# Two norms of a transformer block placed otherwise among the weight slots, and the heads' steps two eighths of a slot later

### What is the reference?

```python
def rmsnorm(x, g):
    y = x * lax.rsqrt(jnp.mean(x * x, axis=-1, keepdims=True) + EPS)
    return y * g

def swiglu(x, w_in, w_out):
    gate, up = jnp.split(x @ w_in, 2, axis=-1)
    return (jax.nn.silu(gate) * up) @ w_out

def mixer(xn, w_in, conv_w, conv_b, gate_i_bias, gate_f_bias, head_gain, w_out):
    bg, cg, hc, q, k, v, o, ig, fg = jnp.split(xn @ w_in, split_points, axis=-1)
    u = depthwise_conv(cg * hc)                      # three taps
    y_conv = bg * (u + conv_b)
    li, lf = ig + gate_i_bias, log_sigmoid(fg + gate_f_bias)
    h = mlstm(q, k, v, li[0], lf[0]) + flip(mlstm(flip(q), flip(k), flip(v), flip(li[1]), flip(lf[1])))
    h = h * lax.rsqrt(jnp.mean(h * h, axis=-1, keepdims=True) + EPS) * head_gain
    return jnp.concatenate([y_conv, sigmoid(o) * h], axis=-1) @ w_out

def first_block(x, ...):
    x = x + 0.5 * rmsnorm(swiglu(rmsnorm(x, g1), w1_in, w1_out), g2)
    x = x + rmsnorm(mixer(rmsnorm(x, g3), ...), g4)
    x = x + 0.5 * rmsnorm(swiglu(rmsnorm(x, g5), w2_in, w2_out), g6)
    return x
```

### Which lines change?

In the mixer the sums and the spread of its norm stand one eighth sooner in the second half of the second slot, and the 24 columns of the second block's modulation (`ada`) are dealt out otherwise. On VectorE the third slot's weights are split after q and k have left PSUM, not between the norm's variance and its spread; the gates' sums along the tokens come before the modulation, and the rest of their chain behind it. All steps of the heads stand two eighths later. In the second feed-forward the sums and the spread run in the third slot, not in the second, and the fourth slot's weights are split ahead of the third's.

```diff
-         (0, "cg", {0: [("rows", 2)], 4: [("S", 0, 0, 0), ("S", 0, 0, 1)], 5: [("S", 0, 0, 2), ("S", 0, 0, 3), ("cols",)], 6: [("prep", 0, 0, 0)],
-                    7: [("vt", 0, 0), ("vt", 0, 1), ("prep", 0, 0, 1), ("weigh", 0, 0, 0)]}),
-         (0, "o", {0: [("weigh", 0, 0, 1)], 2: [("mm", 0, 0, 0), ("div", 0, 0, 0)], 3: [("S", 0, 1, 0)],
-                   4: [("mm", 0, 0, 1), ("S", 0, 1, 1), ("div", 0, 0, 1)], 5: [("S", 0, 1, 2), ("prep", 0, 1, 0)], 6: [("S", 0, 1, 3)],
-                   7: [("prep", 0, 1, 1), ("weigh", 0, 1, 0)]}),
+         (0, "cg", {0: [("rows", 2)], 6: [("S", 0, 0, 0), ("S", 0, 0, 1)], 7: [("S", 0, 0, 2), ("S", 0, 0, 3), ("cols",)]}),
+         (0, "o", {0: [("prep", 0, 0, 0)], 1: [("vt", 0, 0), ("vt", 0, 1), ("prep", 0, 0, 1), ("weigh", 0, 0, 0)], 2: [("weigh", 0, 0, 1)], 4: [("mm", 0, 0, 0), ("div", 0, 0, 0)], 5: [("S", 0, 1, 0)], 6: [("mm", 0, 0, 1), ("S", 0, 1, 1), ("div", 0, 0, 1)], 7: [("S", 0, 1, 2), ("prep", 0, 1, 0)]}),
...
-V_STEPS = {1: [("sums",)], 3: [("ada", 0), ("spread",), ("ada", 1)], 4: [("ada", 2), ("ada", 3)], 5: [("ada", 4), ("ada", 5)]}
+V_STEPS = {0: [("sums",)], 2: [("spread",), ("ada", 0)], 3: [("ada", 1), ("ada", 2)], 4: [("ada", 3), ("ada", 4)], 5: [("ada", 5)]}
...
-        AHEAD = {S_MIX + 1: 1, S_F2I + 1: 2}
+        AHEAD = {S_MIX + 1: 1, S_F2I + 1: 2, S_F2I + 3: 3}
+        OWN = S_MIX + 1, S_F2I + 1
...
-            return (xh, xl) if n in AHEAD else (wh[n % 2], wl[n % 2])
+            return (xh, xl) if n in OWN else (wh[n % 2], wl[n % 2])
...
# ScalarE, feed-forward
+                    if initial and f:
+                        act.wait_ge(slot_used, base_in)
+                        hi_ahead(base_in + 3)
+                        hi(base_in + 2)
+                        for k in range(4):
+                            gained_x(f, k)
                     if initial:
                         root(stage)
...
# VectorE, feed-forward
+                    if f:
+                        lo_ahead(base_in + 3)
+                        lo(base_in + 2)
+                        inverse(stage, 4)
...
# VectorE, mixer
                 elif kind == "spread":
                     inverse(2, 5)
-                    lo(S_MIX + 2)
                     dve.wait_ge(rb_done, NORM[2] + 1)
...
-                    if n:
-                        lo(S_MIX + n + 2)
-                    else:
+                    lo(S_MIX + n + 2)
+                    if n == 0:
+                        mixer_step("rows", 1)
                         mixer_step("ada")
-                        mixer_step("rows", 1)
+                        mixer_step("rows", 3)
...
# TensorE, second feed-forward
                     for j in range(4, KD):
-                        if j == 5:
+                        half_slot(base_in + 1, 1, j, 2)
+
+                    def sums_and_spread(j):
+                        if j == 0:
                             pe.wait_ge(acc_step, ACC[4] + 2)
                             next_sums(1, 4)
-                        elif j == 7:
+                        elif j == 2:
                             spread(stage, 4)
-                        half_slot(base_in + 1, 1, j, 2)
+
+                    in_slot(base_in + 2, 0, 0, (ah, al), steps=sums_and_spread)
+                    pe.wait_ge(hid_ready, NFO + 1)
+                    in_slot(base_in + 3, 0, 2, (ah, al))
```

More of the change, by code:

```diff
@@ L71 @@
          (0, "v", {}),
[4 rows of a table removed]
-                   7: [("prep", 0, 1, 1), ("weigh", 0, 1, 0)]}),
-         (1, "qk", {0: [("weigh", 0, 1, 1)], 2: [("mm", 0, 1, 0), ("div", 0, 1, 0)], 3: [("prep", 1, 0, 0)], 4: [("mm", 0, 1, 1), ("div", 0, 1, 1)],
[6 rows of a table removed]
-         (0, "bg", {0: [("prep", 1, 1, 1), ("weigh", 1, 1, 0)], 1: [("weigh", 1, 1, 1)], 4: [("mm", 1, 1, 0), ("div", 1, 1, 0)],
[3 rows of a table removed]
+         (0, "cg", {0: [("rows", 2)], 6: [("S", 0, 0, 0), ("S", 0, 0, 1)], 7: [("S", 0, 0, 2), ("S", 0, 0, 3), ("cols",)]}),
+         (0, "o", {0: [("prep", 0, 0, 0)], 1: [("vt", 0, 0), ("vt", 0, 1), ("prep", 0, 0, 1), ("weigh", 0, 0, 0)], 2: [("weigh", 0, 0, 1)], 4: [("mm", 0, 0, 0), ("div", 0, 0, 0)], 5: [("S", 0, 1, 0)], 6: [("mm", 0, 0, 1), ("S", 0, 1, 1), ("div", 0, 0, 1)], 7: [("S", 0, 1, 2), ("prep", 0, 1, 0)]}),
+         (1, "qk", {0: [("S", 0, 1, 3)], 1: [("prep", 0, 1, 1), ("weigh", 0, 1, 0)], 2: [("weigh", 0, 1, 1)], 4: [("mm", 0, 1, 0), ("div", 0, 1, 0)], 5: [("prep", 1, 0, 0)], 6: [("mm", 0, 1, 1), ("div", 0, 1, 1)], 7: [("hn", 0, 0)]}),
+         (1, "v", {0: [("hn", 0, 1)], 2: [("hx", 0, 0), ("hx", 0, 1)]}),
+         (0, "hc", {0: [("S", 1, 0, 0), ("S", 1, 0, 1)], 1: [("S", 1, 0, 2), ("hy", 0, 0)], 2: [("S", 1, 0, 3), ("hy", 0, 1), ("prep", 1, 0, 1), ("weigh", 1, 0, 0), ("weigh", 1, 0, 1)], 3: [("hz", 0, 0), ("hz", 0, 1)], 4: [("vt", 1, 0), ("vt", 1, 1)], 6: [("mm", 1, 0, 0), ("S", 1, 1, 0), ("div", 1, 0, 0)], 7: [("S", 1, 1, 1), ("prep", 1, 1, 0)]}),
+         (0, "bg", {0: [("mm", 1, 0, 1), ("S", 1, 1, 2), ("div", 1, 0, 1)], 1: [("S", 1, 1, 3)], 2: [("prep", 1, 1, 1), ("weigh", 1, 1, 0)], 3: [("weigh", 1, 1, 1)], 6: [("mm", 1, 1, 0), ("div", 1, 1, 0)], 7: [("conv", 0)]}),
+         (1, "o", {0: [("mm", 1, 1, 1), ("div", 1, 1, 1), ("hn", 1, 0)], 1: [("hn", 1, 1)], 4: [("hx", 1, 0), ("hx", 1, 1)]}),
+         (1, "cg", {0: [("hy", 1, 0)], 1: [("hy", 1, 1)], 2: [("hz", 1, 0)], 3: [("hz", 1, 1)], 4: [("split", 0)], 6: [("split", 1)]}),
          (1, "hc", {}),
          (1, "bg", {0: [("conv", 1)]})]
-V_STEPS = {1: [("sums",)], 3: [("ada", 0), ("spread",), ("ada", 1)], 4: [("ada", 2), ("ada", 3)], 5: [("ada", 4), ("ada", 5)]}
+V_STEPS = {0: [("sums",)], 2: [("spread",), ("ada", 0)], 3: [("ada", 1), ("ada", 2)], 4: [("ada", 3), ("ada", 4)], 5: [("ada", 5)]}
 WORK = {}
@@ L782, in hi_ahead @@
                 act.wait_ge(raw_full[n % 2], landed[n])
-                nc.scalar.activation(xh[:], raw[n % 2][:], ACT.Copy).then_inc(ahead_hi, 1)
+                nc.scalar.activation(weights(n)[0][:], raw[n % 2][:], ACT.Copy).then_inc(ahead_hi, 1)
             def squares(stage, ready, banks=False):
@@ L920, in ffn, with plain @@
                 last = first_pair + SEVEN[f] - 1
-                def plain(i, after=True):
+                def plain(i):
                     initial = isinstance(i, int) and i == 0
-                    if after and (f or not initial):
-                        hi(base_in + 2, i)
+                    if initial and f:
[4 more added lines that the diff above has]
+                            gained_x(f, k)
                     if initial:
                         root(stage)
-                    if initial and not f:
-                        hi(base_in + 3)
-                        for k in range(3, KD):
+                        if not f:
+                            hi(base_in + 3)
+                        for k in range(4 if f else 3, KD):
                             gained_x(f, k)
@@ L934, in plain @@
                     nc.scalar.activation(sg, gt, ACT.Silu).then_inc(silu_done, 1)
-                    if after and (f or not initial):
-                        hi(base_in + 3, i)
                 def high(k, i, n):
@@ L1010, in ffn @@
                 plain(0)
[L1011 to L1016, removed]
                 moving_sum(sh[:, 0, :, :], "S1")
@@ L1019, in ffn @@
                 moving_sum(sh[:, 1, :, :], "S3")
-                plain(PLAIN[f] - 1, after=False)
+                plain(PLAIN[f] - 1)
                 act.wait_ge(slot_used, base_out - 1)
@@ L1415, in lo_ahead @@
                 dve.wait_ge(ahead_hi, AHEAD[n])
-                nc.vector.tensor_tensor(xl[:], raw[n % 2][:], xh[:].bitcast(fp32), ALU.subtract)
+                high, low = weights(n)
+                nc.vector.tensor_tensor(low[:], raw[n % 2][:], high[:].bitcast(fp32), ALU.subtract)
             def inverse(stage, bank):
@@ L1626, in plain_hidden, with plain @@
                     nc.vector.tensor_tensor(hid[:, bass.ds(i * 2, 2), :], sg, ps[:, 2:4, :], ALU.mult).then_inc(hid_ready, 1)
-                def plain(i):
-                    initial = isinstance(i, int) and i == 0
-                    if initial and not f:
+                def plain():
+                    if f:
+                        lo_ahead(base_in + 3)
+                        lo(base_in + 2)
                         inverse(stage, 4)
-                    lo(base_in + (2 if f or not initial else 3), i)
-                    if initial and f:
+                    else:
                         inverse(stage, 4)
[L1636 to L1642, removed]
+                        lo(base_in + 3)
+                    dve.wait_ge(rb_done, NORM[stage] + 1)
+                    chain.link(nc.vector.tensor_copy(rstd[:], ps[:, 4, :]))
+                    scaled_gate(0)
+                    plain_hidden(0)
                 def low(k, i, n):
@@ L1742, in pair @@
                         hidden(i, par, 1)
[L1744 to L1747, removed]
+                plain()
```

(14 more changed lines are left out.)

### Where does the old version spend its time?

One profiled execution on the slowest core, in us unless ns is written; L12 is line 12 of the kernel. 1 busy time (PEld: TensorE's weight loads), 2 busy tenths in 40 slices (PEclk: granted clock), 3 DMA queues, 4 the chain that ended last, 5 costly groups with the idle time before them and its releaser, 6 DMA issues.

```text
span 1544.2 us, 23031 instructions
## 1 busy us (share of the span) xinstructions
PE 1517.8 (98%) x8917; PEld 1336.6 (87%) x8917; DVE 1017.1 (66%) x1209; ACT 715.6 (46%) x1045; POOL 54.2 (4%) x101
## 2 busy tenths in 40 slices
PE   8999999999899999999999998999999999999998
PEld 7999998889788889899999887788888888888887
DVE  5988886667676647888885325678888765432243
ACT  6544553226565326644443224566666543312134
POOL 1000000002100002000000001000000000000001
PEclk9999999999999999999999999999999999999999
DMA  5233326752322231233334232232222132332321
GB/s 194 83 110 109 109 78 242 234 172 65 93 85 73 82 109 55 87 106 106 97 98 137 81 109 55 55 83 55 70 66 81 55 109 82 109 109 82 109 82 55
DMA packets 134909, 153.23 MB, mean 99 GB/s; under 512 B 3600, under 2 KB 123532, under 8 KB 134844
## 3 DMA queue, kind: packets, MB, share of 16 engines
q1 hardware_dynamic: 131584, 137.38, 28.5%
q0 software_dynamic: 3024, 14.88, 2.9%
q10 hardware_dynamic: 236, 0.06, 0.0%
HBM read 150.08 MB, written 2.23 MB: 99 GB/s over the span
## 4 chain that ended last, share of the span: by engine, by line
PE 94%; DVE 3%; ACT 1%; issue 1%; POOL 0%; DMA 0%; DVEq 0%; ACTq 0%
PE ps L2294 21%; PE ps L2296 21%; PE ps L2295 21%; PE ps L2493 16%; PE ps L2498 8%; PE ps L2764 1%; PE ps L2655 1%; PE ps L2774 1%; PE ps L2747 1%; PE ps L2773 1%; PE ps L2746 1%; PE ps L2375 0%; ACT wh L778 0%; POOL xT L749 0%; DVE wl L1411 0%
## 5 line engine op out<-in xcount | busy, mean ns | idle before, releaser
L2294 PE MATMUL ps<-ah,wh 128*128 128x512 f32 (+1 forms) x1344 | 515.4, 384 | 4.7 <-DVE hid L1620 1.4
L2296 PE MATMUL ps<-ah,wl 128*128 128x512 f32 (+1 forms) x1344 | 504.1, 375 | 0.0
L2295 PE MATMUL ps<-al,wh 128*128 128x512 f32 (+1 forms) x1344 | 503.2, 374 | 0.0
L2294 PEld LDWEIGHTS ps<-ah,wh 128*128 128x128 f32 x1344 | 254.1, 189 | 49.6 <-issue 2.0
L2296 PEld LDWEIGHTS ps<-ah,wl 128*128 128x128 f32 x1344 | 253.0, 188 | 46.0
L2295 PEld LDWEIGHTS ps<-al,wh 128*128 128x128 f32 x1344 | 253.7, 189 | 41.4
L1411 DVE TENSOR_TENSOR wl<-raw,wh 128x2048 fp32r<-128x2048 f32 x53 | 121.4, 2290 | 164.5 <-ACT wh L778 164.1
L778 ACT ACTIVATE wh<-raw 128x2048 fp32r<-128x2048 f32 x54 | 103.2, 1911 | 207.9 <-PE ps L2296 204.2
L2493 PE MATMUL ps<-al,wh 128*128 128x256 f32 x576 | 141.3, 283 | 0.0
L2493 PE MATMUL ps<-ah,wh 128*128 128x256 f32 x576 | 141.3, 283 | 0.0
L2493 PEld LDWEIGHTS ps<-al,wh 128*128 128x128 f32 x576 | 110.6, 192 | 0.1
(11 more groups left out here) (394 smaller groups left out, 2407.9 us busy)
## 6 DMA issues: line engine op xcount, KB each, us to landing
raw<-in_w_ffn_in SPq DMA_DIRECT2D x74, 512.0 KB, 3.6
raw<-in_w_ffn_out SPq DMA_DIRECT2D x22, 1024.0 KB, 5.0
raw<-in_w_in SPq DMA_DIRECT2D x36, 512.0 KB, 4.9
raw<-in_w_in SPq DMA_DIRECT2D x14, 1024.0 KB, 5.6
ada_raw<-in_w_ada POOLq DMA_DIRECT2D x8, 1536.0 KB, 7.1
raw<-in_w_mix_in SPq DMA_DIRECT2D x10, 1024.0 KB, 5.3
raw<-in_w_ffn_in SPq DMA_DIRECT2D x7, 1024.0 KB, 5.4
raw<-in_w_mix_out SPq DMA_DIRECT2D x4, 1024.0 KB, 4.9
```

The lines of the kernel that those rows point to most:

```text
L2294: nc.tensor.matmul(bank, w[0], m[0], start=start, stop=False, skip_group_check=shared)
L2295: nc.tensor.matmul(bank, w[0], m[1], start=False, stop=False, skip_group_check=shared)
L2296: return nc.tensor.matmul(bank, w[1], m[0], start=False, stop=stop, skip_group_check=shared)
```

### What were the times without the change?

| | |
|---|---|
| time, median of 3 | 1547.92 us (1545.93 to 1550.2) |
| profiled execution | 1545.92 us, span 1544.2 us |
| TensorE matmul busy | 1517.8 us (98%) |
| VectorE busy | 1017.1 us (66%) |
| ScalarE busy | 715.6 us (46%) |
| GpSimd busy | 54.2 us (4%) |
| granted TensorE clock, mean | 0.996 |
| DMA | 153.23 MB, mean 99 GB/s |
| chain that ended last | PE 94%, DVE 3%, ACT 1% |

### Faster or slower?

New time over old: 1.002, so close to no change.

The kernel after took 1550.34 us (median, 1549.0 to 1551.71) against 1547.2 us before (1544.66 to 1550.2): ratio 1.002, 95% interval 1.0011 to 1.0029. It is slower by 3.1 us, where 6.1 us less were forecast: a small loss; the interval lies clear of 1, though the two ranges touch. The profiled execution took 1549.84 us with a span of 1548.2 us, 4.0 us more than before.

The account below looks back on a forecast made before the run. TensorE, 98% busy, was taken to set the time, so only its waits and clock could give. Mixer 3.7 + 1.8 - 1.3 - 0.5 = 3.7 us plus second feed-forward 2.4 us: 6.1 us saved, 1541.8 us, range 1539.0 to 1545.5 us.

Parts of the forecast that it names:

- the first score product: Mixer, heads' first score product: asked for some 2.8 us later, ql about 0.8 us sooner, so its 3.7 us wait goes.
- the 1.8 us of half clock there: Mixer, stretch of the wait on ql: granted clock of 0.92 costs 1.8 us, counted as saved.
- the modulation, now behind two scans: Mixer, before the third slot: modulation ends near 404.2 us, TensorE needs its bank at about 402.9, so waits some 1.3 us.
- 0.5 us for all that the later place of the heads' steps costs: Mixer: first head's preparation slips behind the evacuation of cg; 0.5 us loss allowed for its product.
- the second feed-forward would give 2.4 us: Second feed-forward: with sums and spread inside the third slot, waits for root and scaled gate go, saving 2.4 us.
- the strongest way to the other side: Mixer heads: eight products each wait 0.8 us for E and weighing, clock falls 1.8 us more: 1550.0 us; slower, chance 0.04.

### Why was the prediction wrong?

The main cause: every step of the heads was moved two eighths of a slot later, but the other work in VectorE's and ScalarE's queues was not. The split of the next slot's weights, 1.90 us of ScalarE for the high part and 2.29 us of VectorE for the low part, stayed at the fourth eighth, and the evacuations and the sigmoid at the slot's end. The heads' steps passed behind them, and TensorE waits for the heads' steps: four waits behind splits came to 6.1 us. With the steps alone put back the kernel took 1541.83 us and not 1550.34 us, and with the splits moved along by the same two eighths it took 1542.26 us: 8.1 of the 8.5 us are the places of the splits against the steps. In the traces 6.8 and 7.6 us of these are there when TensorE starts the sums of the second feed-forward; the rest comes in the norm behind it, described below. How much is VectorE's part and how much ScalarE's was not told apart, as both were moved together.

Point by point:

- The prediction said that the first score product, moved 2.8 us later with ql slightly sooner, would no longer wait 3.7 us, and that the 1.8 us of half clock there would go. Right: in the kernel after that product does not wait, and the granted clock from 400 to 425 us is 1.00. But the later place was not needed for most of it. With the steps at their old eighths and the norm's chain as changed, the product waited 1.3 us and the granted clock there was 1.00 as well.
- It said that the modulation, now behind two scans, would hold TensorE for 1.3 us before the third slot. Right: 1.30 us.
- It allowed 0.5 us for all that the later place of the heads' steps costs. This is the step that failed. The trace shows 3.0 us on hs, 2.5 us before the last transposes, 1.1 us on E, 0.6 us on vS, and 1.7 us for half clock behind the longest wait (3.3 us at a granted clock of 0.50): 8.9 us in place of 0.5. It had counted one product of the first head alone, which did wait 0.50 us; the same head's second product already waited 0.77 us behind a split. The list of steps is also the order of VectorE and ScalarE; apart from one evacuation ahead of the first head, the prediction never laid their fixed work at the fourth eighth and at the slot's end against the moved steps. Of these engines the Trainium skill says that their queues keep program order ("PSUM — Partial Sum Buffer", section "Engine vs sequencer instructions": "ScalarE/VectorE/GpSimdE queues are strict FIFO"); the trace agrees, with the 2.29 us split at 515.41 us, and 2.08 us of idle time before it, ahead of a scaling whose input was ready when the root ended at 513.57 us.
- One of the moves is on ScalarE. The sigmoid now stands between the two exponentials of a head and brings its own table and the exponential's back. That is 1.28 + 1.06 + 1.28 us between them in the kernel after:

```profile
439.61 1.28 ACT L1158 ACT_TABLE_LOAD   x1
440.90 1.06 ACT L1158 ACTIVATE sgo<-sgo 128x1024 f32<-128x1024 f32 x1
...
442.46 1.28 ACT L1123 ACT_TABLE_LOAD   x1
```

  The kernel before has both loads too, but the first (442.53 us) behind both exponentials and the second (449.89 us) in time that ScalarE had idle. The 2.29 us wait on hs that follows is still the split's: with the splits two eighths later the tables stayed between the exponentials, the wait on hs was gone, and a wait on E of 0.53 us was left. The Trainium skill ("ScalarE: Activation LUTs", section "What ACT_TABLE_LOAD costs") gives about 1283 ns for the load, which these rows bear out, and a drain of about 1380 ns behind each, which they do not show: the sigmoid starts 1.29 us after its load started.
- It said that the second feed-forward would give 2.4 us, its idle time. Right, and if anything a little low: with that part alone the kernel took 1544.08 us against 1547.11 us, 3.0 us less. In the traces of the kernels before and after its gain is 2.7 us: TensorE enters that feed-forward's sums at 600.08 us before and 605.54 us after, 5.46 us behind, and its first product of seven at 647.71 and 650.43 us, 2.72 us behind.
- The mixer's norm and gates' chain, not priced apart, gave 1544.08 - 1541.83 = 2.25 us, the difference of the kernel with the steps put back and the one with the second feed-forward's part alone.
- As the strongest way to the other side it named waits for E and the weighing at each of eight products, 0.8 us each, and one more fall of the clock, at 1550.0 us, and gave it a chance of 0.04. That the measured 1550.34 us is so near is luck: there were six waits in six places, and four of them, 0.77 + 2.29 + 0.56 + 2.52 = 6.1 us, were behind weight splits, which this way did not name; on E there were only 0.50 and 0.59 us. It did name the fall of the clock. The chance for a slower kernel was far too low for a move that changes the order on two engines and was counted for one product.

In parts: -3.0 us (second feed-forward), -2.25 us (norm and gates' chain), +8.5 us (heads' steps). They add up to the measured loss by construction, since each kernel is one step from the next, so the sum checks nothing by itself. What does check the last part is the trace: the 8.9 us of waits and half clock, less the 1.7 us on ql that the kernel with the steps put back still has, are 7.2 us, and TensorE is 7.6 us behind it at the start of the second feed-forward's sums.

Of the 4.0 us between the two spans, 2.7 us are there when the second feed-forward's products begin. The other 1.3 us come in the norm behind it, between 968 and 1005 us, where the kernel after runs part of the way at half clock and the kernel before does not. The kernel before has half clock in that norm as well (a granted clock of 0.72 from 954 to 966 us), but ahead of a wait for VectorE, up to which the lag stays at 2.7 us. What sets where the clock falls there was not tested; the kernel with the steps put back, at 1541.83 us, has it in both places (0.72 from 949 to 961 us, 0.88 from 961 to 975 us).

### What carries over to other kernels?

When steps are moved in a list that several engines follow, write out each engine's own order around the new place, with the fixed work in it, and find the first instruction that another engine waits for: here a step that fell behind one 2.3 us instruction, and behind what that waited for, lost all that a move of some 2.8 us gave. Work that is moved together must be moved with what stands between it, and a cause that can be removed at its root (ql earlier) should be priced before its consumers are moved away from it. After removing one wait, look at what was hidden behind it: here, where a wait of 2.5 us was removed, 1.4 us came back as a wait for weights in the same place, while the clock's loss went.

### What did the runs show of the hardware?

A wait of 3.74 us (kernel before, at 412 us) and one of 2.52 us (kernel after, at 518 us) were each followed by a stretch at a granted clock of 0.50, the lower of its two levels, 1.2 GHz. Waits of 2.29, 1.42, 1.40 and 1.30 us in these kernels were not, with TensorE busy on both sides. The same 3.7 us wait on ql gave a granted clock of 0.86 over 400 to 425 us in the kernel with the second feed-forward's part alone, where the mixer is the same, and 0.93 in the kernel before: the loss around a wait isn't the same from one execution to another.

A table load on ScalarE took 1.28 us, and the next instruction followed at once (1.29 us after the load's start, at 439.61 us in the kernel after).
